# Gathered expert rows: turned by VectorE in 32x32 blocks from a load by quarters, in place of TensorE transposes

### What does this kernel compute?

```python
def grouped_experts(xf, expert_idx, expert_w, e_gate, e_up, e_down):
    ...
    order = jnp.argsort(flat_e)                     # token copies sorted by expert
    ...
    x_rows = jnp.concatenate([xf, zeros], 0)[row_tok].reshape(n_blocks, MOE_BLOCK, D)

    def run(args):
        xb, e = args
        hb = jax.nn.silu(xb @ e_gate[e]) * (xb @ e_up[e])
        return hb @ e_down[e]

    y_rows = lax.map(run, (x_rows, blk_expert)).reshape(n_rows, D)
    return jax.ops.segment_sum(y_rows * row_w[:, None], row_tok, num_segments=T + 1)[:T]
```

### What does the change do?

A quad's rows are loaded by four DMAs in place of one. Quarter j of every row (256 columns, 1 KB) goes to partitions 32 j to 32 j + 31; the row's place within its unit becomes the partition, and the unit becomes a free dimension. One VectorE transpose of 32x32 blocks then writes xT from SBUF to SBUF. The eight TensorE transposes, the two copies out of PSUM and their semaphores go away. VectorE turns the rows of quad q + 1 ahead of the product for the hidden rows of quad q, once the rows have landed and the gate and up products of quad q - 1 have ended. The spare turns are changed alike.

```diff
+def load_quartered(eng, dst, src, sem):
+    width = src.shape[1] // QUARTERS
+    for j in range(QUARTERS):
+        eng.dma_start(dst[j * UNIT:(j + 1) * UNIT, :, :], src[:, j * width:(j + 1) * width].rearrange("(i t) f -> t i f", t=UNIT)).then_inc(sem, 16)
+
+def quarters_turned(dve, dst, src):
+    return dve.transpose(dst.rearrange("p c (i t) -> p i c t", t=UNIT), src.rearrange("p i (a c) -> p i c a", a=UNIT))
...
-        xe = [h1[:, i, :] for i in range(XSLOTS)]
+        xe = [h1[:, i, :].rearrange("p (i n) -> p i n", i=QUARTERS) for i in range(XSLOTS)]
...
                 def load_rows(q):
-                    sp.dma_start(xe[q % XSLOTS], d["XR"][rows(q)]).then_inc(x_in[q % XSLOTS], 16)
+                    load_quartered(sp, xe[q % XSLOTS], d["XR"][rows(q)], x_in[q % XSLOTS])
...
                     if kind == 2:
-                        sp.wait_ge(tp_done, 2 * (n - XSLOTS) + 2)
+                        sp.wait_ge(xT_dve, n - XSLOTS + 1)
...
-                def rows_turned(q):
-                    pe.wait_ge(x_in[q % XSLOTS], 16 * (q // XSLOTS + 1))
...
-                    for c in range(KC):
-                        last = pe.transpose(tpe[c // 4][:, c % 4, :], xe[q % XSLOTS][:, c::KC], ident[:, :])
...
                 def gate_up(q):
-                    pe.wait_ge(xT_dve, 2 * q + 2)
+                    pe.wait_ge(xT_dve, q + 1)
...
-                    if q + 1 < QUADS:
-                        rows_turned(q + 1)
...
                 def rows_turned(q):
-                    for n in range(2):
-                        dve.wait_ge(tp_done, 2 * q + n + 1)
-                        dve.tensor_copy(xT[q % 2][:, 4 * n:4 * n + 4, :], tpe[n]).then_inc(xT_dve, 1)
+                    dve.wait_ge(x_in[q % XSLOTS], 16 * QUARTERS * (q // XSLOTS + 1))
+                    if q >= 2:
+                        dve.wait_ge(gu_done, q - 1)
+                    else:
+                        dve.wait_ge(base_ready, EARLY.index(3 + q) + 1)
+                    quarters_turned(dve, xT[q % 2], xe[q % XSLOTS]).then_inc(xT_dve, 1)
...
                 for q in range(QUADS):
+                    if q + 1 < QUADS:
+                        rows_turned(q + 1)
                     dve.wait_ge(sil_done, q + 1)
                     TT(he[:, q % 2, :], sil[:, q % 2, :], gu[q % 2][:, 1, :], ALU.mult).then_inc(h_ready, 1)
                     if q < HALVES:
                         deferred(q)
-                    if q + 1 < QUADS:
-                        rows_turned(q + 1)
```

More of the change, by code:

```diff
@@ L130, in row_of_layer @@
     return ap[ds(layer, 1), :].broadcast_to([P, ap.shape[1]])
+QUARTERS = 4
+def load_quartered(eng, dst, src, sem):
[4 more added lines that the diff above has]
+    return dve.transpose(dst.rearrange("p c (i t) -> p i c t", t=UNIT), src.rearrange("p i (a c) -> p i c a", a=UNIT))
 def layer_norm_steps(dve, st, x, stats, mv, rstd_in, hold):
@@ L1996, in mix_route_experts @@
         msp = bank[7]
-        tpe, gu, yp = (four(0), four(1)), (pair(2), pair(3)), (bank[6], bank[7])
+        gu, yp = (pair(2), pair(3)), (bank[6], bank[7])
         htp = [pair(4)[:, i, :].rearrange("p (c n) -> p c n", c=2) for i in range(2)]
@@ L2017, in mix_route_experts @@
         stored = ph.sem2("stored")
-        y_all_done, tp_done, xT_dve, gu_done = (ph.sem(n) for n in ("y_all_done", "tp_done", "xT_dve", "gu_done"))
+        y_all_done, xT_dve, gu_done = (ph.sem(n) for n in ("y_all_done", "xT_dve", "gu_done"))
         sil_done, h_ready, ht_done, hT_ready, y_done = (ph.sem(n) for n in ("sil_done", "h_ready", "ht_done", "hT_ready", "y_done"))
         y_dve, rest_ended, last_rows = ph.sem("y_dve"), ph.sem("rest_ended"), d["sw"]["last_rows"]
-        rest_free, rest_in, rest_tp, rest_xT, rest_gu, rest_sil, rest_h = (
-            ph.sem(n) for n in ("rest_free", "rest_in", "rest_tp", "rest_xT", "rest_gu", "rest_sil", "rest_h"))
+        rest_free, rest_in, rest_xT, rest_gu, rest_sil, rest_h = (
+            ph.sem(n) for n in ("rest_free", "rest_in", "rest_xT", "rest_gu", "rest_sil", "rest_h"))
         rest_ht, rest_hT, rest_y, rest_out, rest_stored = (ph.sem(n) for n in ("rest_ht", "rest_hT", "rest_y", "rest_out", "rest_stored"))
@@ L2125, in _ @@
                     sp.wait_ge(rest_free, b + 1)
-                    sp.dma_start(xe[0], d["XR"][ds(row, P)]).then_inc(rest_in, 16)
+                    load_quartered(sp, xe[0], d["XR"][ds(row, P)], rest_in)
                     for n, w in enumerate(("e_gate", "e_up")):
@@ L2216, in p_turned @@
                     last.then_inc(pt_done, 1)
-                def rows_turned(q):
-                    pe.wait_ge(x_in[q % XSLOTS], 16 * (q // XSLOTS + 1))
[L2220 to L2223, removed]
-                    for c in range(KC):
-                        last = pe.transpose(tpe[c // 4][:, c % 4, :], xe[q % XSLOTS][:, c::KC], ident[:, :])
-                        if c % 4 == 3:
-                            last.then_inc(tp_done, 1)
                 def first_gate(n, chunks):
@@ L2336, in _ @@
                     embeddings(i)
-                rows_turned(0)
                 deferred_gate(0)
@@ L2395, in _ @@
                 for b in rest_turns(pe, used):
[L2396 to L2399, removed]
+                    pe.wait_ge(rest_in, 112 * (b + 1))
                     pe.wait_ge(rest_xT, b + 1)
@@ L2913, in _ @@
                 for b in rest_turns(dve, used):
[L2914 to L2917, removed]
+                    dve.wait_ge(rest_in, 112 * (b + 1))
+                    quarters_turned(dve, xT[0], xe[0]).then_inc(rest_xT, 1)
                     dve.wait_ge(rest_sil, b + 1)
```

### Where does the old version spend its time?

The page is one execution under the profiler, slowest core; times in us unless marked ns, Lnnn a source line. Parts: engine busy times, 40 slices in busy tenths (PEclk is TensorE's granted clock), DMA queues, the critical chain, the costliest instruction groups (busy, mean ns, idle before and its releaser), DMA issues. The chain is left out here.

```text
span 2410.7 us, 39658 instructions
## 1 busy us (share of the span) xinstructions
PE 2259.3 (94%) x14524; PEld 1160.4 (48%) x14524; DVE 1159.3 (48%) x2954; ACT 730.1 (30%) x1454; POOL 337.2 (14%) x514
## 2 busy tenths in 40 slices
PE   7999998989999999999699999898989999999986
PEld 3555555657455433333255555455655544333323
DVE  3454545665786322222345554566658752222226
ACT  2555554543211111000145555544423111100012
POOL 1021006830000300000100000297000030000011
PEclk9999999999999999999899999999999999999998
DMA  9567127643510969999753321566324156999976
GB/s 341 171 247 260 60 58 195 186 98 119 194 57 5 368 246 372 406 420 420 273 178 94 123 77 53 149 199 147 130 74 150 32 206 273 360 374 409 420 302 248
DMA packets 229642, 511.87 MB, mean 212 GB/s; under 512 B 60614, under 2 KB 138382, under 8 KB 204088
## 3 DMA queue, kind: packets, MB, share of 16 engines
q1 hardware_dynamic: 181192, 385.63, 44.4%
q0 software_dynamic: 27136, 85.62, 10.1%
q10 hardware_dynamic: 21120, 38.07, 4.2%
HBM read 382.90 MB, written 126.32 MB: 211 GB/s over the span
## 5 line engine op out<-in xcount | busy, mean ns | idle before, releaser
L519 PE MATMUL pj_zp<-pj_w,pj_xT 128*128 128x512 f32 (+1 forms) x1280 | 503.0, 539 | 9.1 <-DMA pj_w<-in_w_in 9.1
L519 PEld LDWEIGHTS pj_zp<-pj_w,pj_xT 128*128 128x128 f32 x1280 | 224.6, 191 | 206.8 <-issue 190.7
L2353 PE MATMUL op_bank<-ex_wgu,h 128*32 128x512 f32 x2688 | 297.1, 594 | 4.6 <-DMA ex_wgu<-in_e_up 4.6
L2176 PE MATMUL op_bank<-op_wout,op_hT 128*128 128x512 f32 x512 | 226.8, 601 | 1.5 <-DVE op_hT L2645 1.5
L2900 DVE TENSOR_TENSOR ex_h<-ex_sil,op_bank 128x256 f32<-128x256 f32 x42 | 17.7, 421 | 368.7 <-ACT ex_sil L2544 368.7
L2353 PEld LDWEIGHTS op_bank<-ex_wgu,h 128*32 128x32 f32 x2688 | 84.7, 110 | 191.9 <-issue 188.8
L2373 PE MATMUL op_bank<-ex_wd,ex_hT 128*32 128x512 f32 x1344 | 156.3, 606 | 8.7 <-DMA ex_wd<-in_e_down 7.2
L2176 PEld LDWEIGHTS op_bank<-op_wout,op_hT 128*128 128x128 f32 x512 | 97.3, 193 | 118.9 <-issue 116.4
L2544 ACT ACTIVATE ex_sil<-op_bank 128x256 f32<-128x256 f32 x42 | 16.1, 384 | 426.6 <-PE op_bank L2353 426.6
L1276 ACT ACTIVATE at_p<-at_s,at_nmx 128x640 f32<-128x640 f32 (+7 forms) x128 | 94.9, 741 | 159.0 <-DVE at_nmx L1239 158.6
L2248 PE MATMUL op_bank<-op_wpg,op_hT 128*128 128x512 f32 x256 | 112.7, 593 | 0.0
(11 more groups left out here) (496 smaller groups left out, 3471.2 us busy)
## 6 DMA issues: line engine op xcount, KB each, us to landing
ex_wgu<-in_e_gate SPq DMA_DIRECT2D x64, 1024.0 KB, 11.5
ex_wgu<-in_e_up SPq DMA_DIRECT2D x64, 1024.0 KB, 14.8
ex_wd<-in_e_down SPq DMA_DIRECT2D x64, 1024.0 KB, 18.4
h<-scratch_XR SPq DMA_DIRECT2D x42, 512.0 KB, 17.0
scratch_XR<-pj_zero POOLq DMA_DIRECT2D x38, 512.0 KB, 7.7
pj_w<-in_w_in SPq DMA_DIRECT2D x8, 2048.0 KB, 18.0
pc_ckv<-in_cache_ckv SPq DMA_DIRECT2D x200, 64.0 KB, 2.1
cv_cch<-scratch_Z POOLq DMA_DIRECT2D x48, 256.0 KB, 4.2
```

The source lines that it names most:

```text
L519: last = pe.matmul(zp[c % ZB][:, 0:cn], xT[:, t % 2, k, :], w[:, k, c0:c0 + cn], start=(k == 0), stop=(k == KC - 1), skip_group_check=True)
L2176: last = pe.matmul(op[n][:, :], hT[:, t, c, :], wout[:, c, n * 512:(n + 1) * 512], start=(c == 0), stop=(c == KC - 1))
L2353: last = pe.matmul(gu[q % 2][part], xT[q % 2][:, c, part], wgu[s][:, :, c, :], start=(c == 0), stop=(c == KC - 1), skip_group_check=True)
```

### How long did it take before?

| | before |
|---|---|
| median of three runs | 2411.34 us |
| profiled execution: its span, and its own time | 2410.7 us; recorded by its span alone |
| TensorE busy | 2259.3 us (94%) |
| VectorE busy | 1159.3 us (48%) |
| TensorE row transposes (line 2225), 336 | 47.1 us |
| VectorE copies of the turned rows (line 2816), 84 | 53.8 us |
| moved by DMA | 511.87 MB, 212 GB/s on average |

### What happened to the run time?

The kernel now needs 2.7% more time.

The changed kernel takes 2475.66 us (median of four runs, 2470.49 to 2486.01) against 2411.28 us (four runs). The ratio is 1.0271, 95% interval 1.0244 to 1.0298: about 64 us slower. The profiled execution took 2486.0 us with a span of 2484.3 us; it is the slowest of the four, so sums read from its trace hold some 10 us more than the median run has.

What follows compares the result with a forecast made beforehand. The prediction took the DMA engines, at their limit beside TensorE, to bound the expert stage. Per layer the load costs 16 us and freed time gives 9: 2411 + 2 x (16 - 9) = 2425 us, range 2390 to 2470.

Steps and rivals of the forecast that it cites:

- The DMA engines, not TensorE alone, bound the stage: Expert stage: a quad's 5.84 MB take 13.9 us at 420 GB/s, more than TensorE's 12.10 us; freed TensorE mostly waits.
- 18 us of the freed time would remain: Expert stage: of 46 us less TensorE time, 9 us per layer stay: 6.6 us earlier slot release, 2.2 us last quads.
- The load would cost 0.75 us per quad: Row loads in 1 KB pieces to 32 partitions each slow the expert stage: 0.75 us per quad, 16 us per layer.
- rows at nearly their full rate: Row loads, mild case: narrow span does not halve the rate, leaving some 0.35 us per quad.
- rows at half of it: Row loads: 32 partitions halve the rate in full, 1.25 us atop some 0.35 per quad, about 2460 us; chance 0.25.
- 1 KB pieces would cost up to 0.7 us per quad: Row loads: from a small-piece stretch at 197 GB/s, share 0.73, a quad's 0.52 MB take 1.25 to 1.94 us.
- VectorE has room for the turn: Expert stage: the VectorE transpose replaces two copies, and VectorE is busy only a quarter of the time.

### Why was the prediction right in direction and wrong in size?

The main cause, measured: each of the four row loads reaches only 32 partitions, and that slows the DMA engines, which limit the expert stage. With the same four transfers, the same 1 KB pieces and the same VectorE turn, but each transfer spread over 128 partitions, the kernel took 2409.75 us; with 32 partitions it took 2475.66 us. With 4 KB pieces, whole rows, still to 32 partitions, it took 2468.6 us, so the size of the pieces is not what made the loss. The forecast was 2425 us, range 2390 to 2470; the direction came true, and the time lies above the range.

- *The DMA engines, not TensorE alone, bound the stage; a faster TensorE mostly waits longer.* Right. With the row load as before and the turn on VectorE, TensorE was relieved of 47.1 us of turns, and the kernel took 2406.56 us against 2411.92 us. The DMA rate from 1000 to 1140 us was 421 GB/s against 420.
- *18 us of the freed time would remain.* Too much: 5.4 us remained in that kernel. Its waits for weights rose from 11.8 to 35.9 us, which was foreseen in kind. Not foreseen was a second give-back: its gate and up products were busy for 307.7 us instead of 297.1, since some ran at a lower granted clock behind such a wait (64 of them took 9.94 us after 3.99 us of idle time, against 7.07 us, and the clock was 0.50 from 1050.13 to 1056.95 us). Between the products of the two stages stand 40 of the 42 turns, and each took 1.09 us until the down products could start: 43.6 us. Less 24.1 of waits, 10.6 of slower products and 1.1 of new waits for VectorE in the deferred gate, that leaves 7.8 us. The two stages became 7.0 us shorter, from the first gate and up product to the last down product (304.3 + 306.5 us before, 302.0 + 301.8 us here).
- *The load would cost 0.75 us per quad, 32 us in all.* This step failed: the term was less than half of what the load cost. Between whole rows over 128 partitions and the change, both with the turn on VectorE, lie 69.1 us over 42 quads, 1.65 us per quad. The price lay between two cases, rows at nearly their full rate and rows at half of it. The second, 1.6 us per quad and a time of 2460 us, was given a chance of 0.25, and its price is the one that came close.

  That it came so close is partly luck, as its two parts missed in opposite directions. The narrow span cost 1.57 us per quad (65.9 us over 42), not 1.25, and the small pieces 0.08 us, not 0.35. The rows themselves did not fall to half their rate: in the trace's packet records, 1000 to 1140 us, a 1 KB row packet takes 75 ns on average with the narrow loads and 48 ns with the wide ones. Over the 512 row packets of a quad on 16 DMA engines the difference is, as an estimate, 0.9 us. What the price left out is that the weights slow as well. An 8 KB weight packet takes 366 ns with the narrow loads and 315 ns with the wide ones. Weight packets that ran for more than half of their time beside row packets took 422 ns with the narrow loads and 320 ns with the wide ones; those with no row packet beside them took 320 and 314 ns. The 2460 us fell short of 2475.66 us mostly because they kept the 18 us of freed time.
- *1 KB pieces would cost up to 0.7 us per quad.* An upper bound, from a stretch in which 5136 of 12320 packets were under 512 B. Over 128 partitions, and together with the step from one transfer to four, they cost 3.2 us in all, 0.08 us per quad.
- *VectorE has room for the turn.* Right as to its busy time, although the turn takes 2.06 us. VectorE stands before it for the rows, 212.2 us in all, and TensorE then waited 10.3 us for hidden rows behind a late turn. With the wide loads TensorE had no such wait, so it is a consequence of the late rows, and small.

Of the 51 us between 2425 and 2475.66 us, the load's term accounts for about 37 and the freed time for about 13. The trace gives the loss a second way. From the first gate and up product to the last down product the two stages took 685.5 us in the changed kernel and 610.8 us before, 74.7 us more. TensorE's waits for weights grew from 11.8 to 88.6 us, its waits for hidden rows came to 10.3 us and those in the deferred gate to 1.1 us, and its slower gate and up products took 28.0 us more; the turns gave back 43.6 us. That makes 72.6 us.

The Trainium skill (SBUF — State Buffer, Door 1: The DMA port swizzle) states that partitions 0 to 31 reach 8 of 16 ports, for 189 GB/s in a transfer of 1 MiB where 128 partitions get 328. The Trainium skill (SBUF — State Buffer, Can I just issue two DMAs to hit both halves?) also states that two concurrent transfers, to tiles at partitions 0 and 64, were only 6% faster than one. The runs agree as far as they go: 304 GB/s while the narrow loads and the traffic beside them arrived, 400 GB/s with wide ones, though two of the four narrow loads went to partitions 64 to 127. That ports are the reason is the page's account; the packet records here don't name ports.

### What carries over to other kernels?

Where the DMA engines are the limit, price a new layout by how many partitions each transfer reaches, and count the traffic beside it as well: a tenth of the stage's bytes in narrow transfers cost the stage almost a fifth of its rate (420 to 345 GB/s). Before an engine is relieved, look at whether the DMA engines are already busy all the time in that stage; here they were, and with the row load as before 24.1 of 43.6 us of freed TensorE time came back as waits for weights and 10.6 us as slower products behind such waits. A rearrangement in the load can be tested for time alone by loads of the same count and size with another span, before its layout is worked out.

### What did the runs show of the hardware that I had not expected?

- A narrow transfer lengthens packets of other transfers in flight: 8 KB weight packets from 315 to 366 ns on average (packet records, 1000 to 1140 us, same piece size and number of transfers), and those that ran for more than half of their time beside row packets from 320 to 422 ns.
- Small pieces alone are cheap here: a 1 KB packet typically takes 46 ns when spread over 128 partitions (its median in that stretch), a 4 KB packet 159 ns; four of the first are 184 ns.
- Waits of 4 to 6 us cost TensorE more than themselves: behind two of them 64 products took 9.42 and 9.94 us instead of 7.07 us, part of them at a granted clock of 0.50. Over the changed kernel that made 28 us more busy time for the same gate and up products (325.1 against 297.1 us).
- The VectorE transpose of 128x1024 float32 took 2.06 us; the two copies of half that tile each from PSUM, which it replaced, took 1.28 us (53.8 us over 42 quads).
